# The last of four weight differences of each mixed unit, computed on VectorE in place of GpSimd, in a one-core encoder block

## The diff under test

POOL makes only blocks 4 to 6 of each mixed unit. Its second instruction (L697) now raises `sums_made`. Block 7 is made by DVE, in a new function `last_sum`, which waits for `sums_made` of its unit and raises a new semaphore, `last_made`. ACT's `mix_convert` waits for `last_made` in place of `sums_made`. DVE runs `last_sum` of unit i+1 ahead of the low part of unit i; at the first unit of each stage it runs `last_sum` of that unit too, and at the last unit of a stage none.

```diff
@@ mix_sums, POOL @@
                     link(nc.gpsimd.tensor_tensor(part[:, 4, :], part[:, 0, :], part[:, 1, :], ALU.subtract))
-                    link(nc.gpsimd.tensor_tensor(part[:, 5:7, :], part[:, 0:5:4, :],
-                                                 part[:, 3:4, :].broadcast_to([P, 2, 2 * P]), ALU.add))
-                    nc.gpsimd.tensor_tensor(part[:, 7, :], part[:, 2, :], part[:, 6, :], ALU.subtract)\
+                    nc.gpsimd.tensor_tensor(part[:, 5:7, :], part[:, 0:5:4, :],
+                                            part[:, 3:4, :].broadcast_to([P, 2, 2 * P]), ALU.add)\
                         .then_inc(sums_made, 1)
@@ mix_convert, ACT @@
-                    act.wait_ge(sums_made, i + 1)
+                    act.wait_ge(last_made, i + 1)
@@ DVE @@
+            def last_sum(i):
+                part = mix_raw(i)
+                dve.wait_ge(sums_made, i + 1)
+                nc.vector.tensor_tensor(part[:, 7, :], part[:, 2, :], part[:, 6, :], ALU.subtract)\
+                    .then_inc(last_made, 1)
+
             def mix_low(n=1):
 
                 for _ in range(n):
                     i = converted.n - U_H if converted.n < U_BB else converted.n - U_MIX + H_UNITS
+                    if i in (0, H_UNITS):
+                        last_sum(i)
+                    if i + 1 not in (H_UNITS, H_UNITS + MIX_UNITS * MIXES):
+                        last_sum(i + 1)
                     dve.wait_ge(hi_done, converted.n + 1)
```

More of the change, by code:

```diff
@@ L348, in block_kernel @@
         x_gained, t_made, t_hi_done, t_lo_done = (sem(n) for n in ("x_gained", "t_made", "t_hi_done", "t_lo_done"))
-        sums_made = sem("sums_made")
+        sums_made, last_made = sem("sums_made"), sem("last_made")
         gated, hid_made, products_read = sem("gated"), sem("hid_made"), sem("products_read")
```

## The computation

```
h = rmsnorm(x); proj = h @ w_in                       # two attention branches
gates = sigmoid(h @ w_gate + b_gate)                  # 2 x 2048 columns
x = x + (gates[0] * (o_a @ w_branch_a) + gates[1] * (o_b @ w_branch_b)) @ w_out
x = x + memory_cross_attention(rmsnorm(x), rmsnorm(mem), w_xq, w_xkv, w_xo)
g, u = split(rmsnorm(x) @ w_gu)                       # 2 x 5632 columns
x = x + (silu(g) * u) @ w_down
return rmsnorm(x)
```

## Baseline

| | us |
|---|---|
| median of three runs | 2714.98 |
| lowest and highest | 2714.59, 2715.38 |
| profiled execution, whole | 2716.75 |
| span of its instructions | 2715.1 |

### Profiler output for the unedited kernel

The page is one execution under the profiler, slowest core; times in us unless marked ns, Lnnn a source line. Parts: engine busy times, 40 slices in busy tenths (PEclk is TensorE's granted clock), DMA queues, the critical chain, the costliest instruction groups (busy, mean ns, idle before and its releaser), DMA issues.

```text
span 2715.1 us, 35479 instructions
## 1 busy us (share of the span) xinstructions
PE 2668.3 (98%) x14030; PEld 2266.2 (83%) x14030; DVE 1935.2 (71%) x1996; ACT 1060.8 (39%) x1121; POOL 1121.3 (41%) x938
## 2 busy tenths in 40 slices
PE   9999999999998999999999999999999999999997
PEld 7888888888887888887788888888888888888886
DVE  6676667777787673664777777787777777777776
ACT  6455453333345542243733333333333332223224
POOL 0211247777710003410376667686666721212120
PEclk9999999999999999999999999999999999999999
DMA  6222334434383363233444343434434364443442
GB/s 238 89 84 74 93 101 132 139 125 140 124 241 109 116 225 116 93 117 101 132 133 139 128 143 126 133 116 132 140 124 145 127 240 136 151 156 125 159 132 78
DMA packets 152755, 363.42 MB, mean 134 GB/s; under 512 B 12080, under 2 KB 79664, under 8 KB 151984
## 3 DMA queue, kind: packets, MB, share of 16 engines
q1 hardware_dynamic: 138992, 316.71, 36.6%
q10 hardware_dynamic: 11072, 35.98, 3.4%
q0 software_dynamic: 2560, 8.91, 0.9%
HBM read 317.52 MB, written 44.04 MB: 133 GB/s over the span
## 4 chain that ended last, share of the span: by engine, by line
PE 86%; DVE 8%; DMA 2%; ACT 1%; issue 1%; POOL 1%; SPq 0%; ACTq 0%; DVEq 0%
PE ps L2230 21%; PE ps L2233 11%; PE acc L2063 9%; PE acc L2065 9%; PE acc L2064 9%; PE acc L2083 6%; PE acc L2084 6%; PE acc L2085 6%; PE acc L2230 4%; PE acc L2233 2%; DVE w_lo L1498 1%; DVE cu L1518 1%; DVE cu L1517 1%; DMA x_tokens<-x_n 1%; DVE cg L1518 1%
## 5 line engine op out<-in xcount | busy, mean ns | idle before, releaser
L1315 DVE TENSOR_TENSOR w_lo<-raw,w_hi 128x1024 fp32r<-128x1024 f32 x248 | 381.2, 1542 | 133.7 <-ACT w_hi L787 133.4
L2230 PE MATMUL ps<-t_both,w_hi 128*128 128x512 f32 x1320 | 414.8, 396 | 1.0 <-DVE cg L1518 1.0
L2063 PE MATMUL acc<-act_both,w_hi 128*128 128x512 f32 (+1 forms) x1024 | 392.5, 383 | 3.5 <-DVE w_lo L1315 3.0
L787 ACT ACTIVATE w_hi<-raw 128x1024 fp32r<-128x1024 f32 x248 | 259.4, 1053 | 336.8 <-PE acc L2085 200.0
L2065 PE MATMUL acc<-act_both,w_lo 128*128 128x512 f32 (+1 forms) x1024 | 386.5, 377 | 0.0
L2064 PE MATMUL acc<-act_both,w_hi 128*128 128x512 f32 (+1 forms) x1024 | 386.3, 377 | 0.0
L2233 PEld LDWEIGHTS ps<-t_both,w_lo 128*128 128x128 f32 x1320 | 248.0, 188 | 58.6
L696 POOL TENSOR_TENSOR raw<-raw 128x256 f32<-128x256 f32 x124 | 121.1, 977 | 376.0 <-DMA raw<-w_stream 375.8
L2083 PE MATMUL acc<-act_both,w_hi 128*128 128x512 f32 x672 | 263.6, 392 | 3.2 <-DVE x L1757 3.1
L1498 DVE TENSOR_TENSOR w_lo<-raw,w_hi 128x1792 fp32r<-128x1792 f32 x83 | 183.5, 2211 | 115.0 <-ACT w_hi L943 113.6
L2084 PE MATMUL acc<-act_both,w_hi 128*128 128x512 f32 x672 | 262.4, 390 | 0.0
(11 more groups left out here) (318 smaller groups left out, 5464.7 us busy)
## 6 DMA issues: line engine op xcount, KB each, us to landing
raw<-w_stream SPq DMA_DIRECT2D x372, 512.0 KB, 3.6
over<-w_stream SPq DMA_DIRECT2D x124, 512.0 KB, 4.8
gate_t<-cg ACTq DMA_DIRECT2D x22, 512.0 KB, 2.7
over<-gate_t SPq DMA_DIRECT2D x22, 512.0 KB, 5.4
up_t<-cu ACTq DMA_DIRECT2D x20, 512.0 KB, 2.6
over<-up_t SPq DMA_DIRECT2D x20, 512.0 KB, 6.2
x<-x_t SPq DMA_DIRECT2D x16, 512.0 KB, 8.9
gate_pair<-h_t POOLq DMA_DIRECT2D x12, 512.0 KB, 4.8
```

The costliest lines, as they stand in the source:

```text
L787: nc.scalar.activation(w_hi[:, s, :], raw[:, s, :], ACT.Copy).then_inc(hi_done, 1)
L1315: nc.vector.tensor_tensor(w_lo[:, s, :], raw[:, s, :], f(w_hi[:, s, :]), ALU.subtract)\
L2063: nc.tensor.matmul(dst, wh, ah, start=start and k == 0, stop=False)
L2230: nc.tensor.matmul(dst, hi[:, w_block, P * j:P * (j + 1)], src[:, :, ks.start + 2 * c + j, toks], start=c == 0 and j == 0, stop=False)
```

## On the chip

New time over old: 1.0070, so slower.

| | us |
|---|---|
| before, median of the runs beside it | 2714.98 (2713.17 to 2715.38, 6 runs) |
| after, median | 2733.86 (2733.17 to 2734.07, 6 runs) |
| ratio | 1.0070, 95% interval 1.0057 to 1.0083 |
| profiled executions, whole | 2716.75 before, 2734.07 after |
| their spans | 2715.1 before, 2732.2 after |

The change makes the kernel 0.7% slower. The forecast was 2734.0 us.

The account below looks back on a forecast made before the run. PE, busy 98%, was taken to bound the kernel, together with its waits for DVE's run behind the read. Terms 20.4 + 2.5 - 4.4 + 0.5 = +19.0 us on 2714.98 gave 2734.0 us, range 2726.8 to 2748.6.

Parts of the forecast that it names:

- The piece without slack: DVE from the read's third instruction to the first low part: no idle time, so added work lengthens the kernel one to one.
- Term 1: New DVE instruction between the read and the first low part: 60 groups at 0.34 us, +20.4 us (+27.6 at 0.46).
- Term 2: Inline pairs, four second-stage groups with DVE's extra multiplications: more new instructions on the chain, +2.5 us, between 0 and 4.
- Term 3: POOL and DVE obstruct each other less at low parts behind the read: -4.4 us, between 0 and -6.6.
- Term 4: Starts of both stages: first low part waits for POOL's sums, high parts wait less; +0.5 us, between -2 and +2.
- The waits costed at 0: DVE's new waits for POOL's sums and ACT's for last_sum, within steady groups: hidden, 1.4 us left before the read.
- one of its own signs of being wrong: At a group's end: the prediction would be wrong if the last low part delays the read.
- more waiting for POOL: Rival: the 1.4 us before the read are gone in most groups, 30 us more, 2764 us; chance 0.09.
- The rival "faster": Slack behind the read, or the new instruction in DVE's 0.51 us idle inside it, leaves only relief: 2708 us; chance 0.04.

Follow-up runs that it names:

- One of four: Changed kernel, but DVE makes block 7 only for unit 4g+6, behind the read, and POOL for the other three: 2730.73 us, ratio 1.0055.
- three of four: Changed kernel, but POOL makes block 7 for unit 4g+6, behind the read, and DVE for the other three: 2714.56 us, ratio 0.9995.
- two ahead: Changed kernel, but last_sum of unit 4g+7 moved ahead of the first low part, so two stand behind the read: 2752.84 us, ratio 1.0131.
- The unread instruction: Kernel where nobody makes block 7 (2706.14 us), plus a 128x256 DVE instruction with unused output ahead of second-stage low parts: 2724.69 us, ratio 1.0033.

## Review

### Why the prediction was right

**The piece without slack.** Its first step was that DVE's work from the read's third instruction to the first low part goes into the time one to one. One of four, three of four and two ahead show it from three sides: +14.9, -1.3 (no difference) and +37.0 us. The unread instruction, added where POOL's third operation is gone, shows it once more, +18.6 with no wait between the engines.

**Term 1, +20.4.** The price of 0.34 is what the trace has, in after (1584.36 to 1584.70) and in 59 of its 60 groups. The Trainium skill, "VectorE: DVE Perf Modes", section "The DRAIN you can't avoid", says that the next instruction does not start until the pipe is empty, and that one which is not held starts earlier. Its first half would have asked for the full 0.42 and a period of 20.0. The trace agrees with its second half: the low part starts 0.08 us before `last_sum` ends, and the period is 19.90.

**Term 2, +2.5.** The four inline intervals are 2.50 longer, 1.36 of it being four times 0.34 of term 1. The term was meant on top of that, where 1.14 are left, so it was 1.4 too much. It is the difference of two larger numbers: by the two kernels in which nobody makes block 7, POOL's absence gives 2.7 us in these intervals, and the instructions on DVE cost 5.3.

**Term 3, -4.4.** The low parts behind a read are all at 2.02 now; the 6.6 us over it are gone. What came back of them can be read outside the inline pairs: 18 intervals of the first stage would add 6.1 and gave 4.5; 36 of the second would add 12.2 and gave 10.0. That is 3.8 back. The term was right in size for the place it was meant for. The run in which nobody makes block 7 shows that POOL's third operation costs 9.1 us in all, so the bound of 6.6, taken from the low parts behind a read alone, was too tight. Much of the rest lies in the inline pairs, where the new instructions took back more than POOL's absence gave.

**Term 4, +0.5.** The two stretches ahead of a stage's first read are -0.62 and +0.14, -0.48 together, so the sign was wrong and the bounds, -2 and +2, held. At the second stage the wait that the term describes is there: `last_sum` of the second unit waits 5.45 us for POOL until 1379.06, the low part of the first unit ends at 1381.42, and PE begins the stage at 1381.56. What made up for it was not separated.

**What no term had.** The interval from read 19 to read 20 should have grown by the 0.34 of term 1 and shrank by 0.76, which is 1.10 less, and the end is 0.93 longer. Both are within what executions of the same program differ by, as said at the table.

The sum was +19.0; the spans differ by 17.1 and the medians by 18.9. So the terms were off by 1.9 against the span: terms 2 and 4 were 1.4 and 1.0 too high, term 3 took back 0.6 too much, and what no term had gives -0.2. The forecast added its sum to the median, and the profiled execution of before was 1.8 us over its median while that of after was 0.2 over. That the number was hit to 0.1 us is luck. That the sum came within 2 us rests on term 1, the largest by far, which the experiments bear out.

**The waits costed at 0** is the step that held in its result and not in its working. The prediction had 1.4 us left ahead of the read, and 0.6 if POOL's next operation slips in. It didn't count that DVE's instructions get longer themselves. In the steady group shown nothing is left: POOL's next two operations make `last_sum` 0.53 and the low part 1.10 us longer, 1.63 in all. So one of its own signs of being wrong came in part: in 18 of 60 groups the read's first instruction has no idle time ahead of it and follows straight on the last low part. What saves the time is the 0.51 us that DVE stands idle inside the read; it is used up in 8 groups only. Who waited for whom in after, 1400 to 2200, DVE's largest wait for POOL (us in total, times, longest):

```profile
DVE raw L1495 <- POOL raw L697: 76.5, 36, 3.3
```

Nearly all of that is hidden. But the deciding point of the rival "more waiting for POOL" was given as 1.4 us of delay, and in the run in which POOL made it too, 0.74 us more on POOL cost 11 us in late reads and 19.5 in longer instructions behind the read. The rival was nearer than its chance of 0.09 suggests.

**The rival "faster"** named the place where the change could have been free, the 0.51 us inside the read. The place is right and the condition was incomplete: it works only with POOL held away (2714.9), and costs 34 us more than before without (2750.2). The Trainium skill, "SBUF — State Buffer", section "SBUF: two separate sides", calls the port pair that VectorE and GpSimd share an exclusive lock: whichever of the two engines starts first has it for the whole instruction, and the other stands. The trace agrees in both directions: POOL's L699 of 1588.54 ends 0.60 us behind DVE's low part, and DVE's `last_sum` of 1610.35 ends 0.28 behind POOL's L697. The prediction had seen the second direction too, in the low part of 2.79, but priced it only behind the read. In the 0.51 us slot and ahead of the read it is what decides.

### What to carry to other kernels

Ask of an engine at 71% not how much is idle but where its idle time lies. Here a 0.42 us instruction costs nothing in three places of a group and 0.34 us in the fourth. The fourth is found by a test on the trace of before: look for a group in which one instruction of DVE happens to be longer, and see whether the next period is longer by as much. Moving small work from GpSimd to VectorE came free in this kernel only where VectorE was idle, GpSimd did not run beside it and its consumer was still served early. A wait that held the idle engine back was worth more than the move itself.

### What the runs showed of the hardware that was not expected

A VectorE instruction that reads two SBUF operands and starts while a GpSimd operation runs is lengthened by it, and by an amount that can be worked out. In the thirteen traces 617 of the 128x256 instructions and 871 of the low parts of 128x1792 took over 0.05 us more than their 0.42 or 2.02. Every one of the 617 ended 0.28 us behind the end of a GpSimd operation, and every one of the 871 ended 1.89 us behind one, to within 0.02. So such an instruction ends as if it began 0.13 or 0.14 us before the GpSimd operation ended. That gives 0.60 beside one that ends 0.32 us later, 0.95 beside one that ends 0.66 later, 1.25 beside one that ends 0.97 later, and 3.12 for a low part beside one that ends 1.23 later. The other way round, the GpSimd operations of 128x256 shown beside a low part (1588.54 before, 1595.76 in after) end 0.60 us behind it, for 0.74 alone.

The read's additions, with one operand in PSUM, stayed at 0.69 while GpSimd ran beside them, in all 355 cases of before.

Two VectorE instructions with both operands in SBUF and no wait for each other overlap by 0.08 us, for 0.42 ahead of 2.02 as for 2.02 ahead of 2.02, with or without GpSimd's third operation.
